# Two transformer blocks on eight Trainium2 cores: the FFN's end interleaved with its norm, the output product through four half tiles, reloads moved to SyncE

## The chip, the cores and the metric

The kernel runs on the 8 NeuronCores of one Trainium2 chip, each with its own TensorE (PE), VectorE (DVE), ScalarE (ACT), GpSimd (POOL) and SyncE (SP). The metric is the device time in microseconds of the slowest core. Three runs of the kernel before gave 1775.81, 1776.04 and 1777.44 us, so the median is 1776.04 us.

## What is computed

Two blocks over a sequence of 1024 tokens, model width 1024, in fp32. The first block is a token mixer (a short convolution beside a chunked recurrence, its heads normed) with an output product, then an RMS norm with a residual, a gated FFN of width 2816 with a causal convolution of three taps, and again a norm with a residual. The second block opens with a norm and a wide input product. Cut to what the change touches:

```python
mix = concat([y_a, y_b], -1) @ w_out              # output product
h = x + rms_norm(mix, post_mix_g)
f = causal_dwconv(rms_norm(h, pre_ffn_g) @ w_up, ffn_conv_w) + ffn_conv_b
gate, up = split(f, 2)
ffn = (gelu(gate) * up) @ w_down                  # FFN
h = h + rms_norm(ffn, post_ffn_g)                 # the FFN's norm
z = rms_norm(h, g_mix) @ w_in_2                   # second block's input product
```

## The kernel before

Activations lie with channels on the 128 partitions, 8 tiles of 128 channels (m or k = 0 to 7), and tokens along the free axis, T = 1024, in two halves b of HT = 512 columns. Every engine has its own hand-written order of instructions, and semaphores tie them. PSUM is four tensors `ps[0]` to `ps[3]` of 1024 columns, each of two halves.

**Weights in units.** A product with weights runs in three terms, high by high, high by low, low by high. A unit is 128x1024 of weights: SP loads it into `w_raw[n % 2]` (`load`), ACT or POOL makes its rounded high part `w_hi[n % 2]` (`weight_high` on ACT for units in `ACT_HIGHS`, else `copy` on POOL), POOL its low part `w_lo[n % 2]` (`split`, which then raises `w_ready`), and PE uses it and raises `w_used`. A split of unit n waits until unit n - 2 is used up (`w_used` at n - 1). A triple below means the three matmuls of one 128x128 block on 512 columns.

**Chunk loop (about 349 to 545 us).** The recurrence goes through 16 chunks of 64 tokens. In each, PE makes z, DVE copies it (`copied`), PE makes u, DVE copies, PE makes the state s. The operands of four chunks at a time come back from DRAM by `chunks_reload(g)` on SP. `keep_off(g)` on DVE masks one of them (`w_all`) and stands at the start of chunks 1, 5 and 9; PE needs its result in chunks 2, 6 and 10 (`off_first`). `first_reload` on SP loads quarter 0, waits, loads the gates' weights `g2`, waits until u of chunk 0 is done, and then loads quarter 1. Between the stages PE fills in parts of the output product for the convolution's half of its inputs (`jobs`), whose sums go through `o_st` to DRAM (`o_scr`).

**Output product (545 to about 616 us).** ACT reloads those sums into `o1`, issues the residual input `h`, norms the heads of the second half of tokens (`squares`, `factors`, `normed_hi`) together with DVE (`head_norm`, `normed_lo`). PE makes for b = 0, 1 and m = 0 to 7 a tile of 12 matmuls in `ps[m % 2]`, half b, and from m = 2 waits until DVE has added tile m - 2 to `o1` (`summed`).

**FFN.** 22 pairs of up units (`up1`); the convolution on DVE, the GELU on ACT; every two pairs a `joint_down`. The last two are done by `last_down(p, m, b)`: four tiles of p = 20 in both halves early, then for b = 0 and 1 the rest, each tile added by DVE (`last_sum`). The sum of squares over channels for the norm is `half_sum(q, b, m)`: ACT squares a half tile into one of four slots (`half_square`), and PE sums it by a matrix of ones in fp32. For the FFN's output (q = 2) all of b = 0 stands among the tiles of b = 1, and all of b = 1 after them. Then ACT forms the factor (`half_root`: Ln, Exp), DVE scales and adds to h (`residual`), ACT makes the high part (`high`) and DVE the low part (`low`) of the next input. `first_units` runs the next product's first two units by halves with the half sums of h (q = 3) between, and `in2` the other nine.

Of the kernel before, what the change touches and what calls it, by code (L numbers as in the profile page):

```python
# [132 lines left out]

INVERSE_HIGHS = range(CONV1 + 6, UNITS_IN1)
ACT_HIGHS = (0, 1) + tuple(INVERSE_HIGHS) + tuple(range(U_FFN1 + 2, U_IN2))

# [41 lines left out]
def build_program(nc, x_in, p_in, weights, params, consts, dists, w2_in, a2_in, g2_in, eye_in, own_w, gain_in, out):  # L178
    ctx = ExitStack()
    with ctx:  # L180
# [114 lines left out]
        f_lo = at("f_lo", [P, FB, T], A4 + 12, F32R)  # L295
        fpg = at("fpg", [P, T + 2], A4 + 24)
# [201 lines left out]
        LAST_TILES = (ps[2], ps[3], ps[0], ps[1])  # L498
# [10 lines left out]
        def _(sp):  # L509
# [21 lines left out]
            def first_reload():  # L531
# [6 lines left out]
                conv_half(0)  # L538
                sp.wait_ge(*d_sh.at(14, "mix"))
                sp.dma_start(g2[:], g2_in).then_inc(g2_in_sem, 16)  # L540
                sp.wait_ge(*p_r.at(0, "u", 1))
                chunks_reload(1)
# [12 lines left out]
            for i in range(1, UNITS // 2):  # L555
                for s in range(2):
# [8 lines left out]
                    if 2 * i + s == U_OUT1 + 6:  # L565
                        chunks_reload(3)
                        sp.dma_start(dist[:], dists).then_inc(dist_in, 16)

# [15 lines left out]
        def _(pool):  # L584
# [5 lines left out]
            def split(n, s, it):  # L590

                pool.wait_ge(w_landed[s], 16 * it + 16)
                pool.wait_ge(w_used, n - 1)
                if n in ACT_HIGHS:
                    pool.wait_ge(a_wh.sem, ACT_HIGHS.index(n) + 1)
                else:
                    copy(w_hi[s][:], w_raw[s][:]).then_inc(*l_hi.inc("hi"))
                    pool.wait_ge(l_hi.sem, l_hi.emitted)
                nc.gpsimd.tensor_tensor(w_lo[s][:], w_raw[s][:], w_hi[s][:].bitcast(F32), ALU.subtract).then_inc(w_ready, 1)  # L599
# [15 lines left out]
        def _(pe):  # L615
# [346 lines left out]
            def half_sum(q, b, m):  # L962

                pe.wait_ge(half_sq, KT * (2 * q + b) + m + 1)
                if m == 0:
                    pe.wait_ge(*(a_gl.at(2 * NP - 1, "ln"), (half_var, b + 1), d_f_last.at(KT - 1, "add"), d_f_last.at(KT * b + KT - 1, "add"))[q])
                mm(ps[1 + b][:, 0:HT] if q == 2 else ps[3][:, HALVES[b]], ptile("ones"), half_tile[m % 4], start=m == 0, stop=m == KT - 1).then_inc(half_added, 1)  # L967

            for b in range(2):

                for m in range(KT):
                    n = U_OUT1 + KT + b * KT // 2 + m // 2
                    pe.wait_ge(w_ready, n + 1)
                    if m > 1:
                        pe.wait_ge(*d_o1.at(KT * b + m - 2, "add"))
                    for k in range(NP):
                        if m == 0:
                            pe.wait_ge(*d_gl.at(NP * b + k, "lo"))
                        for j, (w, x) in enumerate(((w_hi, m1_hi), (w_hi, m1_lo), (w_lo, m1_hi))):
                            ins = mm(ps[m % 2][:, HALVES[b]], w[n % 2][:, NP * (m % 2) + k, :], x[:, k, HALVES[b]],  # L980
# [60 lines left out]
            def last_down(p, m, b):  # L1041
# [3 lines left out]
                for q, (w, x) in enumerate(((w_hi, f_hi), (w_hi, f_lo), (w_lo, f_hi))):  # L1045
                    ins = mm(LAST_TILES[m % 4][:, HALVES[b]], w[n % 2][:, m, :], x[:, p % FB, HALVES[b]], start=not last and q == 0,  # L1046
# [5 lines left out]
            for m in range(4):  # L1052
# [1659 lines left out]
```

## Time and profile before

| | core 2 (slowest) | core 0 |
|---|---|---|
| span, us | 1789.8 | 1762.5 |
| mean granted TensorE clock | 0.969 | 0.985 |
| PE busy in the span, us | 1706.2 | |
| DVE, ACT, POOL busy, us | 1039.0, 540.8, 425.6 | |

The profiled execution took 1791.91 us, its slowest core's span being 1789.8 us; the median of the three timed runs is 1776.04 us. A core's busy time counts an instruction from its start to its end, and a matmul that starts before the last one has drained counts as two in count but not in time, so the spacing of starts tells what PE could do: triples that follow one another start every 0.68 us. L980 is the output product, L967 `half_sum`, L1046 `last_down`, L1027 the first two units after a norm, L1080 `in2`, L1519 `keep_off`, L1611, L1761 and L1635, L1640 the DVE adds and `residual`.

### The profile page before, as it was taken

The page shows a single profiled execution, that of the slowest core. Times are in us where ns is not written, and L with a number is a line of the kernel's source. Part 1 is how long each engine was busy: PE and PEld are TensorE (multiplying, and loading weights), DVE is VectorE, ACT ScalarE, POOL GpSimd, SP SyncE. Part 2 cuts the span into 40 slices and gives each one's busy share as a digit, 9 for nine tenths or more (in the row PEclk, how much of TensorE's full clock was granted, in tenths as well). Part 3 has the DMA queues.
Part 4 walks back from the last instruction along what each step waited for, and adds up shares of the span by engine and source line. Part 5 has one row for each costly group of instructions (what it writes and reads, how often), then busy time and mean ns, then how long its engine had stood idle before and what let it go on. Part 6 is the DMA issues. An engine that isn't in the chain of part 4 may idle for free.

```text
span 1789.8 us, 24663 instructions; the slowest of 8 cores (1761.0 to 1789.8 us)
## 1 busy us (share of the span) xinstructions
PE 1706.2 (95%) x10670; PEld 1318.4 (74%) x10670; DVE 1039.0 (58%) x1099; ACT 540.8 (30%) x705; POOL 425.6 (24%) x170
## 2 busy tenths in 40 slices
PE   7999999969897999999999999999999899999998
PEld 5777788857675658888888888888887477666675
DVE  5566789523355477575575575575575653233784
ACT  5443311223352352111111111111111650033674
POOL 2443332322323502222222222222221244100000
PEclk9999999989998888899999999999999999999999
DMA  6123343443416501111111111111111012493893
GB/s 190 37 89 100 94 154 106 130 126 124 124 62 188 153 12 48 48 47 48 47 48 48 47 48 49 54 48 51 47 48 36 24 37 81 123 341 115 294 332 126
DMA packets 77594, 175.61 MB, mean 98 GB/s; under 512 B 26408, under 2 KB 32936, under 8 KB 77488
## 3 DMA queue, kind: packets, MB, share of 16 engines
q1 hardware_dynamic: 43312, 137.44, 24.1%
q10 hardware_dynamic: 34176, 36.61, 6.7%
q8 instruction: 84, 1.38, 0.3%
q14 instruction: 22, 0.18, 0.0%
HBM read 154.07 MB, written 19.92 MB: 97 GB/s over the span
## 4 chain that ended last, share of the span: by engine, by line
PE 86%; DVE 5%; DMA 4%; ACT 2%; issue 1%; POOL 1%; SPq 0%; ACTq 0%; DVEq 0%; POOLq 0%
PE ps L626 41%; PE ps L1010 12%; PE ps L1080 4%; PE ps L1251 4%; PE ps L837 3%; PE ps L741 2%; PE ps L967 2%; PE ps L1027 2%; PE ps L1113 2%; PE ps L1127 2%; PE ps L980 2%; PE ps L648 1%; PE ps L683 1%; DMA o<-o_scr 1%; PE ps L1046 1%
## 5 line engine op out<-in xcount | busy, mean ns | idle before, releaser
L599 POOL TENSOR_TENSOR w_lo<-w_raw,w_hi 128x1024 fp32r<-128x1024 f32 x118 | 297.7, 2523 | 653.8 <-ACT w_hi L2155 650.2
L626 PE MATMUL ps<-u_hi,w_hi 128*128 128x512 f32 x1072 | 339.5, 398 | 12.2 <-DVE w_lo L1335 10.7
L626 PE MATMUL ps<-u_lo,w_hi 128*128 128x512 f32 x1072 | 333.9, 393 | 0.0
L626 PE MATMUL ps<-u_hi,w_lo 128*128 128x512 f32 x1072 | 333.5, 393 | 0.0
L626 PEld LDWEIGHTS ps<-u_hi,w_hi 128*128 128x128 f32 x1072 | 203.4, 190 | 60.4 <-DVE w_lo L1335 10.7
L626 PEld LDWEIGHTS ps<-u_lo,w_hi 128*128 128x128 f32 x1072 | 203.9, 190 | 42.7
L626 PEld LDWEIGHTS ps<-u_hi,w_lo 128*128 128x128 f32 x1072 | 203.9, 190 | 42.7
L588 POOL TENSOR_TENSOR w_hi<-w_raw,cst 128x1024 fp32r<-128x1024 f32 x46 | 118.9, 2585 | 426.2 <-PE ps L626 147.7
L2155 ACT ACTIVATE w_hi<-w_raw 128x1024 fp32r<-128x1024 f32 x72 | 76.2, 1058 | 341.3 <-PE ps L626 248.7
L1699 DVE TENSOR_TENSOR o<-o,ps 128x1024 f32<-128x1024 f32 x72 | 87.6, 1217 | 45.5 <-PE ps L1010 45.0
L1010 PE MATMUL ps<-f_hi,w_hi 128*128 128x512 f32 x320 | 100.8, 396 | 0.1
L1010 PE MATMUL ps<-f_lo,w_hi 128*128 128x512 f32 x320 | 99.9, 394 | 0.0
L1010 PE MATMUL ps<-f_hi,w_lo 128*128 128x512 f32 x320 | 99.8, 394 | 0.0
L1704 DVE TENSOR_TENSOR fpg<-ps,rs 128x1024 f32<-128x1024 f32 x22 | 27.0, 1226 | 103.0 <-PE ps L626 102.9
L1335 DVE TENSOR_TENSOR own_lo<-ring,own_hi 128x1024 fp32r<-128x1024 f32 x64 | 75.2, 1221 | 15.4 <-ACT own_hi L2474 13.6
L1708 DVE TENSOR_TENSOR fpu<-ps,rs 128x1024 f32<-128x1024 f32 x22 | 27.0, 1226 | 87.6 <-PE ps L626 87.6
L2375 ACT ACTIVATE f_hi<-sq 128x1024 fp32r<-128x1024 f32 x21 | 22.3, 1061 | 177.0 <-DVE sq L1750 177.0
L1010 PEld LDWEIGHTS ps<-f_hi,w_hi 128*128 128x128 f32 x320 | 60.4, 191 | 15.6 <-DVE o L1699 3.5
L1010 PEld LDWEIGHTS ps<-f_lo,w_hi 128*128 128x128 f32 x320 | 61.1, 191 | 12.8
L1010 PEld LDWEIGHTS ps<-f_hi,w_lo 128*128 128x128 f32 x320 | 61.0, 191 | 12.8
L2474 ACT ACTIVATE own_hi<-ring 128x1024 fp32r<-128x1024 f32 x64 | 65.8, 1056 | 14.3 <-PE ps L1251 14.3
L1679 DVE TENSOR_SCALAR sums<-fpg,par 128x1024 f32<-128x1024 f32 x22 | 63.3, 2879 | 0.8
(365 smaller groups left out, 2909.8 us busy)
## 6 DMA issues: line engine op xcount, KB each, us to landing
w_raw<-weights SPq DMA_DIRECT2D x120, 512.0 KB, 3.7
ring<-own_weights SPq DMA_DIRECT2D x114, 512.0 KB, 11.4
x<-xT SPq DMA_DIRECT2D x8, 512.0 KB, 12.3
o_scr<-o_st ACTq DMA_DIRECT2D x16, 256.0 KB, 2.8
o<-o_scr ACTq DMA_DIRECT2D x2, 2048.0 KB, 21.2
h<-xT ACTq DMA_DIRECT2D x8, 512.0 KB, 9.3
bon_scr<-q ACTq DMA_DIRECT2D x4, 512.0 KB, 2.7
kap_scr<-k_st ACTq DMA_DIRECT2D x4, 512.0 KB, 2.8
```

Source lines behind the costliest of these rows:

```text
L588: return nc.gpsimd.tensor_tensor(dst, src, ones, ALU.mult)
L599: nc.gpsimd.tensor_tensor(w_lo[s][:], w_raw[s][:], w_hi[s][:].bitcast(F32), ALU.subtract).then_inc(w_ready, 1)
L626: ins = mm(acc[:, c], w[s][:, k, :], x[:, c], start=start and j == 0, stop=stop and j == 2)
L837: ins = mm(ps[1][:, HT:], w[n % 2][:, NP * (j % 2) + k, :], x[b][:, k, :], start=k + q == 0, stop=k == NP - 1 and q == 2)
L1010: ins = mm(ps[2 + m % 2][:, c], w[u % 2][:, 4 * t + g, :], x[:, b, c], start=t + q == 0, stop=t == 1 and q == 2)
L1080: ins = mm(ps[j % 2][:, c], w[n % 2][:, k, :], x[:, k, c], start=k == 0 and q == 0, stop=k == KT - 1 and q == 2)
L1251: ins = mm(acc[:, c], x[:, k, :], w[:, c], start=first and k + j == 0, stop=last and k == KT - 1 and j == 2)
L1335: return V.tensor_tensor(dst, src, hi.bitcast(F32), ALU.subtract)
L1679: V.tensor_scalar(dst[:], src[:, 2:], par[:, bass.ds(tile_ + fc + 4 * NF1, 1)], par[:, bass.ds(tile_ + PAR["ffn_conv_b"], 1)], ALU.mult, A ...
L1699: V.tensor_tensor(o1[:, m, :], o1[:, m, :], ps[2 + m % 2][:], ALU.add).then_inc(*d_fa.inc(f"add{m}"))
L2155: A(w_hi[n % 2][:], w_raw[n % 2][:], ACT.Copy).then_inc(*a_wh.inc("hi"))
L2474: A(own_hi[n % HB][:], ring[n % RING][:], ACT.Copy).then_inc(*a_wh.inc("hi"))
```

## The change

Four edits that are made together.

1. Chunk loop: quarter 1 is reloaded when z of chunk 0 is done, ahead of the load of `g2`; `keep_off` moves from the start of chunks 1, 5, 9 to their end.
2. Output product: a tile goes to one of four halves (`out1_bank`) and waits for the add of tile m - 4. The reload of the sums and of x is issued by SP, between loads of weights; the first half of the sums two weight loads ahead of the second. ACT makes the high parts of four units, and loads the Ln table ahead of its use.
3. FFN's end: the weights of its last unit go into a free third of `f_hi` and `f_lo`, so they can be split while the last pair of up units runs, and the two units after it can be split two units sooner; ACT makes their high parts.
4. FFN's norm: 7 early triples instead of 8; `half_sum` of b = 0 starts two tiles after the tile it sums, b = 1's three tiles after; five of the eight `residual(0, m)` stand between the adds of b = 1, each behind the add; ACT loads tables ahead (`next_table`). The first two units of the input product run side by side with the rest of the half sums between (`first_units_in2`); unit 2 goes to `ps[2]`, and the transposes of h (`turn8`) come behind it.

```diff
+OUT1_HIGHS = range(U_OUT1 + KT + 2, U_OUT1 + KT + 6)
-ACT_HIGHS = (0, 1) + tuple(INVERSE_HIGHS) + tuple(range(U_FFN1 + 2, U_IN2))
+ACT_HIGHS = (0, 1) + tuple(INVERSE_HIGHS) + tuple(OUT1_HIGHS) + tuple(range(U_FFN1 + 2, U_IN2 + 2))
+        spare = (NF1 - 3) % FB
+        def weights_at(n):
+            if n == U_IN2 - 1:
+                return [f[:, spare, :].rearrange("p (k m) -> p k m", m=P) for f in (f_hi, f_lo)]
+            b = (n + (n >= U_IN2)) % 2
+            return w_hi[b], w_lo[b]
+        def weights_free(n):
+            return n - {U_IN2 - 1: 3, U_IN2: 2, U_IN2 + 1: 2}.get(n, 1)
-        LAST_TILES = (ps[2], ps[3], ps[0], ps[1])
+        LAST_BANKS = (((2, 0), (3, 0), (0, 0), (1, 0)) * 2,
+                      ((3, 1), (0, 1), (2, 1), (2, 0), (3, 0), (1, 0), (2, 0), (3, 0)))
+        LAST_AFTER = (None,) * 4 + (0, 1, 2, 3), (None,) * 3 + (4, 5, 7, KT + 3, KT + 4)
+        LAST_EARLY = ((0, 0, "add6"), (1, 2, "add6"), (0, 1, "add7"), (1, 0, "add7"), (0, 2, "evg"), (1, 1, "evg"), (0, 3, "evu"))
...
@@ SP
                 conv_half(0)
+                sp.wait_ge(*p_r.at(0, "z", 0))
+                chunks_reload(1)
                 sp.wait_ge(*d_sh.at(14, "mix"))
                 sp.dma_start(g2[:], g2_in).then_inc(g2_in_sem, 16)
-                sp.wait_ge(*p_r.at(0, "u", 1))
-                chunks_reload(1)
+            def sums_reload(b):
+                for q in range(2):
+                    sp.wait_ge(o_out[q], 16 * KT)
+                sp.wait_ge(*d_gl.at(NP - 1, "lo"))
+                sp.dma_start(o1[:, :, HALVES[b]], o_scr[:, :, HALVES[b]].rearrange("m p t -> p m t")).then_inc(o_in[b], 16)
...
+                    if 2 * i + s in (U_OUT1 + KT + 2, U_OUT1 + KT + 4):
+                        sums_reload((2 * i + s - U_OUT1 - KT - 2) // 2)
+                    if 2 * i + s == U_OUT1 + KT + 7:
+                        x_reload()
@@ PE, output product
-                    if m > 1:
-                        pe.wait_ge(*d_o1.at(KT * b + m - 2, "add"))
+                    if KT * b + m > 3:
+                        pe.wait_ge(*d_o1.at(KT * b + m - 4, "add"))
@@ PE, FFN's end
+                    if b == 0 and m > 1:
+                        half_sum(2, 0, m - 2)
+                    if b and m < 2:
+                        half_sum(2, 0, KT - 2 + m)
+                    if b and m > 2:
+                        half_sum(2, 1, m - 3)
@@ PE, first_units_in2
+                block(0, 0, 0)
+                for m in (5, 6):
+                    half_sum(2, 1, m)
+                block(0, 0, 1)
+                half_sum(2, 1, 7)
+                block(0, 0, 2)
+                for k in range(3):
+                    block(1, 0, k)
+                for k in range(3, KT):
+                    for j in range(2):
+                        block(j, 0, k)
+                    half_sum(3, 0, k - 3)
+                for k in range(KT):
+                    for j in range(2):
+                        block(j, 1, k)
+                    if 0 < k < 4:
+                        half_sum(3, 0, k + 4)
+                    if k >= 4:
+                        half_sum(3, 1, k - 4)
+                for m in range(4, KT):
+                    half_sum(3, 1, m)
@@ ACT, output product
+            for i in range(NP):
+                squares(1, i)
+            next_table()
             factors(1, range(NP))
+            weight_high(OUT1_HIGHS[0])
+            normed_hi(1, 0)
+            normed_hi(1, 1)
+            weight_high(OUT1_HIGHS[1])
+            for i in (2, 3):
                 normed_hi(1, i)
+            for n in OUT1_HIGHS[2:]:
+                weight_high(n)
```

## Rows read from the trace of the kernel before

**Rows 1.** Spans and mean granted clocks of two cores.
```profile
core 0: 1762.5 us, clock 0.985
core 2: 1789.8 us, clock 0.969
```

**Rows 2.** Waits of PE, core 2: us in total, times, longest.
```profile
PE ps L980 <- DVE o L1611: 13.6, 3, 8.1
PE ps L760 <- DVE z_m L1579: 10.3, 1, 10.3
```

**Rows 3.** Chunk loop, timelines, core 2: start, duration, operation, [idle before].
```profile
354.42 0.29 DVE L1579 COPY z_m<-ps 128x128 f32<-128x128 f32 x1 [2.58 <-PE ps L741]
...
373.82 1.23 DVE L1519 TENSOR_TENSOR w_all<-w_all,cst 128x1024 f32<-128x1024 f32 x1 [11.34 <-DMA w_all<-wall_scr]
...
361.01 0.43 SPq L526 DMA_DIRECT2D kap_r<-kap_scr  x1
...
375.31 0.48 PE L760 MATMUL ps<-kap_r,kv 64*64 64x128 f32 x2 [10.34 <-DVE z_m L1579]
```

**Rows 4.** Output product, timelines of core 0: PE, ACT and its queue, DVE.
```profile
557.12 0.76 PE L980 MATMUL ps<-m_hi,w_hi 128*128 128x512 f32 x1 [7.72 <-DVE o L1611]
...
578.12 0.76 PE L980 MATMUL ps<-m_hi,w_hi 128*128 128x512 f32 x1 [3.94 <-DVE o L1611]
...
540.11 4.50 ACTq L2309 DMA_DIRECT2D o<-o_scr  x1
...
544.64 1.28 ACT L2244 ACT_TABLE_LOAD   x1 [2.91 <-issue]
...
550.33 2.12 DVE L1538 TENSOR_TENSOR gn_t<-gn_t 128x512 f32<-128x512 f32 x1 [10.26 <-ACT gn_t L2247]
```

**Rows 5.** Chain that ended last, core 0, output product: start, us, what.
```profile
578.12 8.44 PE ps L980 x24
```

**Rows 6.** Tile `o`, core 0: landing of the two halves' reloads.
```profile
DMA to landing us min/median/max: 16.5/19.4/22.4
```

**Rows 7.** FFN's end, timelines, core 2: DVE, POOL, PE.
```profile
1366.10 2.70 DVE L1718 TENSOR_SCALAR sq<-fpu,par 128x512 f32<-128x512 f32 x1
...
1371.09 0.54 DVE L1718 TENSOR_SCALAR sq<-fpu,par 128x512 f32<-128x512 f32 x1
...
1366.13 2.39 POOL L599 TENSOR_TENSOR w_lo<-w_raw,w_hi 128x1024 fp32r<-128x1024 f32 x1 [8.49 <-ACT w_hi L2155]
...
1364.64 0.39 PE L1046 MATMUL ps<-f_hi,w_hi 128*128 128x512 f32 x1
...
1373.17 0.47 PE L1046 MATMUL ps<-f_hi,w_hi 128*128 128x512 f32 x1 [2.93 <-DVE f_lo L1335]
```

**Rows 8.** Chain that ended last, core 2, in the FFN's norm.
```profile
1405.12 2.72 DVE h L1640
...
1427.35 0.70 PE ps L1027 x3
1428.06 0.86 PE ps L967 x2
```

**Rows 9.** Norm and input product, timelines, core 2: PE, then DVE, then POOL.
```profile
1409.21 2.08 PE L967 MATMUL ps<-sums,cst 128*128 128x512 f32 x2 [3.21 <-ACT sums L2323]
...
1452.91 0.71 PE L1080 MATMUL ps<-u_hi,w_hi 128*128 128x512 f32 x2
...
1431.10 0.75 DVE L1336 SCALAR_TENSOR_TENSOR u_lo<-h,par,u_hi 128x512 fp32r<-128x512 f32 x1
...
1433.15 0.75 DVE L1336 SCALAR_TENSOR_TENSOR u_lo<-h,par,u_hi 128x512 fp32r<-128x512 f32 x1
...
1446.11 2.39 POOL L588 TENSOR_TENSOR w_hi<-w_raw,cst 128x1024 fp32r<-128x1024 f32 x1 [38.82 <-PE ps L1027]
```

**Rows 10.** The same 60 us of the FFN, core 0, then core 2: PE first; PEclk third from last.
```profile
680.00:740.00 60.00, 59.99 (x265) 49.38 (x264) 36.27 (x27) 9.56 (x10) 12.00 (x5) 1.00 0.15 52
...
680.00:740.00 60.00, 60.00 (x230) 49.96 (x229) 42.12 (x29) 11.02 (x12) 12.87 (x5) 0.81 0.15 44
```

## What the change was predicted to do

> **What bounds the kernel now.** I read the page first. PE is busy for 1706 of 1789.8 us, so nearly all of the time is PE's own work, which this change leaves as it is: no matmul is added or dropped. What can be won is where PE stands still, or runs at its lower clock after standing still. Second, the list of PE's waits: the two longest stalls after the start are one of 10.3 us in the chunk loop and three, 13.6 us in all, in the output product [rows 2]. Third, the spans of the cores: core 2, which is the slowest, ran at a lower granted clock than core 0 for part of the time [rows 1, 10]. A stretch where PE waits costs the same on both. I take the chunk loop and the FFN's end from core 2, and the output product from core 0, because there core 2's clock is the lower one. Fourth, the timelines around each of the three places.
>
> **Part 1, the chunk loop.** PE stands for 10.34 us before u of chunk 1, since DVE can't copy z while it waits at `keep_off` for the quarter's last piece [rows 3]. The quarter's first transfer was issued at 361.01. Its new release, z of chunk 0, is there when DVE copies z, at 354.42, so it goes out 6.6 us sooner, and by the same 12.8 us to the mask (373.82 less 361.01) it is there at 367.2. The mask now stands behind chunk 1's last work on DVE. Without the stall PE starts u of chunk 1 at 365.0, and u, gate products and s take some 5 us and DVE's steps behind them 1 us more, so DVE comes to the mask at about 371.5: 4 us of cover. PE needs it only behind 24 matmuls of `jobs` (24 by 0.23 = 5.5 us), so the mask's 1.23 us is hidden here. Added costs: `g2` now queues behind the quarter. Both together are the same bytes as before, so by the same 12.8 us they are down by about 367.2, and PE asks for `g2` at about 367: 0 to 1 us. In chunks 6 and 10 the mask has only 6 matmuls (1.4 us) of cover on PE against 1.23 us plus the ops ahead of it: 0 to 1 us for the two. SP's queue holds nothing urgent behind the two reloads (the next weights are used after 14 us or more). Behind the stall PE runs at its lower level of 1.2 GHz for some 3 us; that goes too, about +1. Sum: 10.3 + 1 - 1 - 1 = 9.3; I take 9.0, with bounds of 5 (the quarter is no faster and `g2` is late) and 11.
>
> **Part 2, the output product (core 0).** Today tile 2 waits 7.72 us for the add of tile 0, which waits on the reload of the sums and on DVE's first head norm; two more waits, the last of 3.94 us, follow because DVE does four head norms between the adds [rows 4]. What moves:
> - ACT's queue no longer issues the reloads. Its second issue took 4.50 us and held the Ln back by 2.91 us, and the Ln table (1.28 us) is loaded ahead [rows 4]. The first factor can be there 3 to 4 us sooner than 550.33. But DVE's next two steps read the reloaded bonus and gate, which I can't see landing before 550, so I give this 2.5 us only: first norm done at about 554 and not 556.3.
> - The first half of the sums goes out with the second held back by two weight loads. It landed 16.5 us after its issue with the other half in flight [rows 6]; alone I expect 14 to 16, so about 554.
> - PE has four tiles instead of two before it needs an add. It stood from 549.4 (557.12 less 7.72) [rows 4]; two more tiles, 24 matmuls by 0.23 (a third of a triple of 0.69 [rows 8]), keep it until 554.9. So the wait of 7.72 us shrinks to 0 to 1.
> - Then DVE sets the pace: three norms of four steps, four low parts and seven adds, 23 ops on 128x512 by 0.54 to 0.75 as such ops take alone in rows 7 and 9 (mean 0.65: 14.9), and one POOL low part in the middle, which holds DVE for 2.4 as at 1366.10 [rows 7]: 17.3 us, to about 571. The high part for b = 1's first unit stands behind the last `normed_hi` on ACT, so it is made from about 569 to 570, and POOL's low part (2.39) is done at 572.4. This is the new wait: PE can do tile 7 once DVE has added tile 3, half-way through (about 565), is through with b = 0 at 567.5 and stands 4.9 us.
> Tile 0 of b = 1 then starts at 572.5, takes 2.7 us and 2.9 more for the lower clock (behind the wait of 3.94 two tiles take 8.44 where 24 by 0.23 would be 5.5 [rows 5]) and ends at 578.1. Before it ended at 578.12 + 8.44 = 586.56. Gain 8.5. Behind it the order is as before; the x reload goes out at about 575 instead of 579, so it isn't late. I take 8.5. Bounds: 11.4 without the dip of the clock, 3 if the reloads stay as slow as 16.5 to 22.4 us and the weights of the unit behind them are late by as much as their queue holds.
>
> **Part 3 and 4, FFN's end and norm (core 2).** From the first early triple at 1364.64 to `in2` at 1452.91 are 88.3 us [rows 7, 9]. PE's own work there is 64 triples (32 of `last_down`, 32 of the first two units) by 0.69 and 32 half sums by 0.86 [rows 8]: 44.2 + 27.5 = 71.7. So 16.6 us are waits, low clock and the transposes. After the change I find these:
> - Before `f_lo`: DVE's first tap took 2.70 us beside POOL's low part of the last unit where the same form alone takes 0.54 [rows 7]. The split now runs right behind the GELU, from about 1363.1 to 1365.5, beside an add out of PSUM that isn't held. `f_lo` comes 2.16 us sooner, at 1371.0; seven early triples end at 1369.5. Wait 1.5.
> - `half_sum(2, 0, 0)` is asked for three triples (2.1) later, but DVE first finishes the other half (four steps of 0.54 to 0.75 and a wait for ACT), then adds, then ACT squares: about 4.3. Wait 2.2.
> - `half_sum(2, 1, 7)`: the high part of the second unit on ACT is followed by POOL's low part, which falls among the residuals and holds one of them as at 1405.12 (2.72 for 0.69) [rows 8]. Wait 1.8.
> - `half_sum(3, 0, 0)` stands behind the second factor on ACT. Wait 1.0.
> - In between DVE needs 2.05 us for a tile (1431.10 to 1433.15 [rows 9]), PE two triples and a half sum, 2.24: PE is the slower one, so no wait. That is what goes: the 14 us from the last half sum of b = 0 to the first triple, with the wait of 3.21 us among them [rows 9].
> - Unit 2's split starts when unit 0 is used up, 2.39 each for high and low [rows 9]: 4.9 against PE's 0.69 + 5 by 0.86 = 5.0. Wait 0 to 0.3. The transposes fall into the wait for unit 4's weights that is there anyway.
> Sum of waits 6.8; 16.6 - 6.8 = 9.8. A dip of the clock, as behind the 2.93 us today, would take 1.6: 8.2. I take the middle, 9.0; bounds 2 (eight half sums each wait about 1 us for their squares) and 14 (all waits but the first two go).
>
> **Sum.** 9.0 + 8.5 + 9.0 = 26.5 us. The profiled execution took 1791.9 us (span 1789.8 and 2.1 around it): 1765.4. The parts are waits and not shares, so the median of 1776.0 becomes 1749.5.
>
> **Rivals.** (a) *The reloads collide.* On SP the half of the sums stands ahead of the weights of units 11 and 13, and it runs beside the bonus and gate; they come 4 us later and part 2 gives 3: 1755. For it: 16.5 us for 2 MB says that the engines are full. Against: half of the bytes are held back. The Trainium skill, "DMA: Bandwidth & Descriptors", section "Issuing engines are not separate DMA queues", says that transfers started by different engines share the same 16 DMA engines and interleave, so that moving an issue only saves the issuing engine's time. By it the reload itself isn't a bit faster, and only ACT's 2.91 us and the order count. (b) *The norm waits for its squares.* Half sums stand among tiles, each wants add, square and sum in turn, and each is late by 0.5 to 1 us; parts 3 and 4 give 3: 1755. Against: the slack is two triples and a half sum, 2.2 us, for steps of about 1.9. (c) *The chunk loop gives 3*, since `g2` or the masks of chunks 6 and 10 take the wait's place: 1755. (d) Two of these at once: 1761. (e) *Slower:* core 2 had a granted clock of 0.81 where core 0 had 1.00, 230 matmuls against 265 in 60 us, 13% less [rows 10], and its span is 27.3 us longer in all [rows 1]. If a PE with fewer pauses brings the slowest core into that state for 270 us more, it costs 35 us (0.13 by 270): 1784. It decides from about 230 us on (0.13 by 230 = 30, which is the forecast's gain and 0.2%). For it: the stages around are PE's densest. Against: the FFN on core 0 is as dense as can be and ran at 1.00.
>
> **Chances.** Forecast 0.60 (its own range 1742 to 1757), (a) 0.13, (b) 0.09, (c) 0.06, (d) 0.05, within 0.2% 0.03, (e) 0.04. The range leaves out a little below 1740 and some 0.09 above 1762, so 1740 to 1762 holds 8 in 10 or a bit more. A measurement of this kernel tells 0.2% (3.6 us) from no change; faster 0.93, same 0.03, slower 0.04.
>
> **What would show it.** PE's wait for z_m at chunk 1 gone and the mask done before chunk 2. In the output product no wait of over 1 us before tile 4, one of about 5 us for POOL's `w_lo` before b = 1, and ACT's Ln without an issue wait. At the FFN's end a first tap of 0.54 us, a wait of about 1.5 us, no gap between the last half sum of b = 0 and the next triple, and about 79 us from the first early triple to `in2`. Wrong would be: waits of L967 for ACT at most half sums, a wait for `g2`, or DMA releasers in the output product.

## The result and the profile after

The kernel after takes 1756.88 us (median of five runs), the kernel before, on the same chip, 1777.44 us: the ratio is 0.9882, with a 95% interval of 0.9869 to 0.9896. The gain is thus about 20.6 us where 26.5 were forecast. The profiled execution took 1758.06 us.

By stage, from the first instruction of one PE line to the first of the next, as the mean of the eight cores:

| stage | before | after | gained | forecast |
|---|---|---|---|---|
| chunk loop (first transposition to first output product), us | 199.7 | 196.8 | 3.0 | 9.0 |
| output product (to first half sum) | 43.0 | 36.7 | 6.3 | 8.5 |
| FFN's end and norm (first early triple to `in2`) | 87.9 | 78.8 | 9.1 | 9.0 |

The FFN between them takes the same on the cores that kept their clock (754.2 to 754.4, then 754.4 to 754.7 us). The three sum to 18.4 us. The 2.2 us to 20.6 I don't place: the stages are means of one profiled execution, and the metric is the slowest core's.

The cores after, which answer to [rows 1]: span and mean granted clock.

```profile
core 0: 1752.1 us, clock 0.992
core 2: 1746.0 us, clock 0.990
core 7: 1755.6 us, clock 0.988
```

The waits of PE after. First core 2 from 345 to 378 us, around chunks 0 to 2; there the kernel before had the wait of 10.3 us for z_m [rows 2, 3]. L792, L825 are PE's products and transpositions of a chunk (L741, L774 before).

```profile
PE ps L792 <- issue: 1.8, 1, 1.8
PE ps L825 <- ACT inv_all L2302: 1.6, 2, 1.2
PE ps L825 <- issue: 1.0, 1, 1.0
```

Then core 0 in the output product, 540 to 592 us, where three waits for `o` stood before:

```profile
PE ps L1031 <- POOL w_lo L650: 4.8, 1, 4.8
PE ps L1031 <- DVE o L1705: 2.4, 1, 2.4
```

And core 2 at the FFN's end and norm (1325 to 1425 us):

```profile
PE ps L1018 <- ACT sq L2422: 4.2, 3, 1.7
PE ps L1098 <- DVE f_lo L1430: 1.5, 1, 1.5
```

The waits that the change aimed at are gone or shrunk. In the chunk loop two waits for nothing that the profile shows ("issue") have come. Core 2's chunk loop in stretches of five microseconds shows where its time went, first before. Columns: stretch, length, busy time (and instructions) of PE, PEld, DVE, ACT, POOL; then granted clock, DMA share, GB/s.

```profile
355.00:360.00 5.00, 4.43 (x150) 4.32 (x149) 1.95 (x5) 2.35 (x5) 0.00 (x0) 0.80 0.02 3
360.00:365.00 5.00, 3.76 (x164) 3.26 (x158) 1.94 (x6) 3.21 (x7) 0.00 (x0) 1.00 0.36 121
365.00:370.00 5.00, 0.00 (x0) 0.00 (x0) 0.00 (x0) 2.04 (x4) 4.50 (x1) 0.73 1.00 260
370.00:375.00 5.00, 0.00 (x0) 0.00 (x0) 1.18 (x2) 0.00 (x0) 0.00 (x0) 0.50 0.93 248
375.00:380.00 5.00, 4.69 (x51) 3.54 (x52) 1.50 (x6) 0.00 (x0) 0.00 (x0) 0.50 0.02 7
```

The same after:

```profile
355.00:360.00 5.00, 3.44 (x130) 3.09 (x125) 2.59 (x6) 2.14 (x5) 0.00 (x0) 1.00 0.99 297
360.00:365.00 5.00, 3.03 (x112) 2.88 (x116) 1.45 (x5) 2.87 (x6) 0.00 (x0) 0.70 0.98 258
365.00:370.00 5.00, 3.99 (x76) 3.69 (x70) 0.96 (x4) 2.20 (x4) 4.51 (x1) 0.50 0.20 75
370.00:375.00 5.00, 5.00 (x86) 3.00 (x87) 1.34 (x6) 0.63 (x3) 0.00 (x0) 0.77 0.00 0
```

Before, the reload's ten microseconds (DMA share 1.00 and 0.93) fell where PE had no instruction at all. After, the same bytes move from 353.69 on, under PE's densest stretch: PE is busy for 3.44 and 3.03 of 5 us at a DMA share of 0.99 and 0.98, though no engine holds it, and then it runs at 1.2 GHz for about 10 of the 15 us from 360 on (granted clock 0.70, 0.50 and 0.77, where 0.50 is this level). From the loop's start to 4 us behind the first gate product, the cores after have 3.8 us of issue waits on average (2.8 to 5.3); before it was 0.7 (0 to 2.1).

At the output product the timeline of core 0 shows DVE, the first add and PE's first matmuls behind each wait; it answers to [rows 4].

```profile
545.41 1.28 ACT L2250 ACT_TABLE_LOAD   x1
...
551.20 0.69 DVE L1633 TENSOR_TENSOR gn_t<-gn_t 128x512 f32<-128x512 f32 x1 [6.93 <-ACT gn_t L2348]
...
556.51 0.83 DVE L1639 TENSOR_TENSOR gn_t<-gn_t,bon 128x512 f32<-128x512 f32 x1 [4.04 <-DMA gate<-gate_scr]
...
560.09 0.69 DVE L1705 TENSOR_TENSOR o<-o,ps 128x512 f32<-128x512 f32 x1 [2.03 <-DMA o<-o_scr]
...
560.93 0.47 PE L1031 MATMUL ps<-m_hi,w_hi 128*128 128x512 f32 x1 [2.41 <-DVE o L1705]
...
578.92 0.74 PE L1031 MATMUL ps<-m_hi,w_hi 128*128 128x512 f32 x1 [4.76 <-POOL w_lo L650]
```

The table load is ahead of its use and without an issue wait. But DVE stood 4.0 us for the gate's landing in the middle of its first head norm and then 2.0 us for the sums.

At the FFN's end, core 2, the stage as one window, first before (1364.6 to 1452.9 us), with the columns as above:

```profile
1364.60:1452.90 88.30, 78.83 (x265) 50.40 (x265) 56.97 (x77) 46.63 (x71) 17.35 (x8) 0.94 0.07 20
```

and after (1331.8 to 1410.5 us):

```profile
1331.80:1410.50 78.70, 72.96 (x258) 47.73 (x256) 52.33 (x75) 41.99 (x65) 10.99 (x6) 1.00 0.06 21
```

PE's idle time went from 9.5 to 5.7 us (length less busy), 3.7 less, and the granted clock from 0.94 to 1.00, which is 0.06 by 88.3 or 5.3 us. Together that is 9.0 of the 9.6 us that core 2 gained.

### The profile page after: what moved, and what is told of

It reads as the page before. It is cut to its first block, busy times and chain, and to the rows that moved or that the text cites. A ratio compares the mean times of both kernels' runs of the same rounds, so it can differ in the third digit from the quotient of the medians.

```text
span 1755.6 us, 24673 instructions; the slowest of 8 cores (1745.6 to 1755.6 us)
## 1 busy us (share of the span) xinstructions
PE 1682.6 (96%) x10670; PEld 1302.3 (74%) x10670; DVE 1024.0 (58%) x1099; ACT 546.4 (31%) x715; POOL 410.4 (23%) x164
## 4 chain that ended last, share of the span: by engine, by line
PE 84%; DVE 6%; DMA 4%; ACT 2%; issue 2%; POOL 1%; SPq 0%; ACTq 0%; DVEq 0%; POOLq 0%
PE ps L677 40%; PE ps L1061 13%; PE ps L1134 4%; PE ps L1346 4%; PE ps L888 3%; PE ps L792 2%; PE ps L1208 2%; PE ps L1018 2%; PE ps L1222 2%; PE ps L699 1%; PE ps L1031 1%; PE ps L825 1%; DMA o<-o_scr 1%; PE ps L1156 1%; DVE own_lo L1430 1%
## 5 line engine op out<-in xcount | busy, mean ns | idle before, releaser
L636 POOL TENSOR_TENSOR w_hi<-w_raw,cst 128x1024 fp32r<-128x1024 f32 x40 | 103.2, 2581 | 357.3 <-PE ps L677 148.2
L2256 ACT ACTIVATE w_hi<-w_raw 128x1024 fp32r<-128x1024 f32 x77 | 81.3, 1057 | 323.4 <-PE ps L677 203.9
L2466 ACT ACTIVATE sums<-sums 128x1024 f32<-128x1024 f32 x22 | 23.3, 1061 | 125.6 <-DVE sums L1783 125.6
```

Of the source, the lines that this page charges most:

```text
L636: return nc.gpsimd.tensor_tensor(dst, src, ones, ALU.mult)
L2256: A(weights_at(n)[0][:], w_raw[n % 2][:], ACT.Copy).then_inc(*a_wh.inc("hi"))
```

## The experiments

The question is where 6 of the chunk loop's 9 us and 2 of the output product's 8.5 went. The theory for the first (A) is that a reload under way keeps PE short of instructions, and that before it did so in the shade of the wait that was removed. Rivals are named with each run. Each kernel was timed against the kernel before on the same chip. The figures of a stage are means of the eight cores as above. "Issue waits" are those of PE in the chunk loop, in two parts: early, up to 4 us behind the first gate product, and late, from there to the first output product. The first gate product itself moves: it starts 28.8 us behind the loop's start before, 24.6 after, and 18.1 to 18.8 in mask_alone and the kernels whose names begin with late and high. There the second quarter's reload falls under "late", so between such kernels only the sum of the two parts can be compared.

| kernel | ratio to before (95% interval) | chunk loop, us | issue waits early + late | output product |
|---|---|---|---|---|
| before | | 199.7 | 0.7 + 4.6 | 43.0 |
| after | 0.9882 (0.9869 to 0.9896) | 196.8 | 3.8 + 5.8 | 36.7 |
| chunk_alone | 0.9986 (0.9950 to 1.0021) | 198.3 | 4.3 + 5.8 | 42.8 |
| out_alone | 0.9957 (0.9941 to 0.9972) | 200.1 | 0.4 + 5.5 | 36.8 |
| chunk_undone | 0.9902 (0.9887 to 0.9918) | 202.0 | 0.8 + 6.5 | 36.4 |
| extra_transfer | 1.0034 (1.0022 to 1.0045) | 205.8 | 0.8 + 8.6 | 42.7 |
| extra_long_rows | 1.0041 (1.0019 to 1.0062) | 209.5 | 0.8 + 10.6 | 42.8 |
| mask_alone | 0.9965 (0.9953 to 0.9978) | 193.7 | 0.3 + 8.3 | 43.1 |
| paced | 0.9884 (0.9864 to 0.9904) | 192.4 | 0.4 + 1.5 | 36.7 |
| out_split | 0.9874 (0.9855 to 0.9894) | 198.0 | 4.5 + 6.7 | 35.1 |
| late_reload | 0.9853 (0.9808 to 0.9898) | 193.0 | 0.5 + 8.0 | 36.7 |
| late_paced | 0.9835 (0.9796 to 0.9874) | 190.8 | 0.8 + 5.7 | 36.5 |
| late_pairs_split | 0.9808 (0.9763 to 0.9852) | 187.5 | 0.5 + 4.3 | 35.0 |
| high_earlier | 0.9808 (0.9794 to 0.9822) | 186.5 | 0.7 + 3.5 | 30.7 |

A single profiled loop varies: with the same code in it, before and out_alone have 199.7 and 200.1 and chunk_undone 202.0 us, after and out_split 196.8 and 198.0. A difference of under 2 us between two loops says nothing. The cores of one execution differ by more: 186.5 to 200.8 us in mask_alone.

### The edits one by one

**chunk_alone**, the kernel before with the chunk loop's edit:

```diff
+                sp.wait_ge(*p_r.at(0, "z", 0))
+                chunks_reload(1)
                 sp.wait_ge(*d_sh.at(14, "mix"))
                 sp.dma_start(g2[:], g2_in).then_inc(g2_in_sem, 16)
-                sp.wait_ge(*p_r.at(0, "u", 1))
-                chunks_reload(1)
...
             for c in range(NCH):
-                if c and c % (NCH // GR) == 1 and c < NCH - NCH // GR:
-                    keep_off(c // (NCH // GR) + 1)
...
                     masked_pairs(c + 1, 1)
+                if c and c % (NCH // GR) == 1 and c < NCH - NCH // GR:
+                    keep_off(c // (NCH // GR) + 1)
                 gn_slot(c, 4)
```

> The kernel before with the chunk loop's edit alone: the second quarter's reload released by z of chunk 0, g2 behind it, the mask behind chunk 1's last work. The prediction gave this edit 9.0 us; in the changed kernel the loop (first transposition to first output product, mean of the eight cores) went from 199.7 to 196.8 us only. Theory A: PE's own instruction supply stands still while the reload fills the DMA engines. Before, this fell under the 10 us wait for z_m; now it lies open. Then the edit alone gives the same 2 to 4 us, and PE shows 3 to 5 us of issue waits between the first transposition and the gate products, where the kernel before has 0 to 2. Theory B: the other edits disturb the loop (the code of the later stages moved), and the edit alone gives 8 to 10 us. Theory C: the stretch of lower clock behind the pauses eats the gain; then issue waits are as before and the granted clock between 360 and 375 us is low.

Its ratio of 0.9986 can't be told from 1. The loop takes 198.3 us instead of 199.7, and the early issue waits are 4.3 us. The edit is worth little by itself, and theory B is out: it isn't the neighbouring edits that spoil it. The issue waits of theory A are there. The low clock of theory C is there as well, behind the issue waits and not in place of them.

**out_alone**, the kernel before with the output product's edit (that part of the diff above).

> The kernel before with the output product's edit alone (four half tiles, reloads on SyncE, high parts of four units on ScalarE). In the changed kernel the stage (first output product to first half sum) is 36.4 to 37.5 us where it was 42 to 43.4. Theory A: the edit stands for itself and gives 6 to 7 us with the same waits, 2.4 to 3 us for the sums' reload and 4.8 us for POOL's low part. Theory B: the stage was shorter because the chunk loop's end had changed too; alone it gives under 4 us or over 8.

The stage went from 43.0 to 36.8 us, as in the kernel after, and the kernel is 0.43% or 7.6 us faster (5.0 to 10.5). Theory A.

**chunk_undone**, the kernel after with `first_reload` and `keep_off` as before.

> The changed kernel with the chunk loop's edit undone. Theory A: it is 2 to 4 us slower than the changed kernel, near 1760 us, and the time less that of the kernel with the output product's edit alone is the FFN's end and norm, 9 to 10 us. Theory B (edits disturb each other): 8 to 10 us slower, near 1766.

It is 0.98% or 17.4 us faster than the kernel before, 3.5 less than the kernel after by the two ratios; their intervals overlap. 17.4 less the 7.6 of out_alone leaves 9.8 us for the FFN's end and norm, and that stage gained 9.1. So the edits add within the noise, and most of the shortfall lies in the chunk loop.

### What the reload does to PE

**extra_transfer**, the kernel before with four more transfers that nobody needs, in a quiet stretch:

```diff
+                    if 2 * i + s == U_OUT1 + 5:
+                        for x, src in enumerate((kap_scr, bet_scr)):
+                            for y in range(2):
+                                sp.dma_start(extra_scr[x][:, :, 256 * y:256 * y + 256], src[:, :, 256 * y:256 * y + 256]).then_inc(extra_out, 16)
```

> The kernel before, and one load more: four transfers of 512 KB with rows of 1 KB (2 MB, as a quarter has) from the scratch of kap and bet to a scratch that nobody reads, issued on SyncE at about 414 us, where the DMA engines are quiet and nothing waits for a transfer. Theory A (PE's instructions come late while transfers fill the DMA engines): 2 to 4 us slower, and between 412 and 430 us PE has one to three issue waits of 1 to 3 us that the kernel before hasn't there. Theory B (issue waits come with the chunk's own work, whatever the DMA does): no difference, within 0.5 us. The conv half that is queued behind it on SyncE at 429 us isn't late in either case.

The loop got 6.0 us longer (205.8 against 199.7) and the kernel 0.34%, again 6.0 us. (The transfers hold 2 MB; a quarter is 1.5 MB, two of 512 KB and two of 256.) Core 1, before and with them. First the kernel before, 410 to 440 us:

```profile
410.00:420.00 10.00, 10.00 (x289) 8.55 (x287) 3.93 (x14) 3.33 (x10) 4.75 (x2) 1.00 0.33 108
420.00:430.00 10.00, 10.00 (x228) 7.73 (x227) 4.30 (x12) 3.60 (x10) 0.00 (x0) 1.00 0.08 29
430.00:440.00 10.00, 10.00 (x291) 8.27 (x293) 3.08 (x10) 3.54 (x11) 4.75 (x2) 1.00 0.62 170
```

Then with the transfers, the same windows:

```profile
410.00:420.00 10.00, 10.00 (x257) 7.78 (x255) 3.08 (x10) 2.97 (x8) 4.75 (x2) 1.00 0.16 56
420.00:430.00 10.00, 7.75 (x249) 6.53 (x248) 3.87 (x11) 3.21 (x9) 0.00 (x0) 1.00 0.72 113
430.00:440.00 10.00, 6.93 (x93) 4.96 (x92) 1.80 (x6) 1.04 (x3) 0.00 (x0) 0.81 0.65 181
```

its waits of PE from 380 to 470 us:

```profile
PE ps L746 <- issue: 8.1, 3, 4.5
PE ps L779 <- issue: 3.2, 2, 2.2
```

and SyncE's issues:

```profile
420.29 1.18 SPq L567 DMA_DIRECT2D extra_scr<-kap_scr  x2
421.52 5.91 SPq L567 DMA_DIRECT2D extra_scr<-bet_scr  x2
```

PE's 20 us from 420 on had no pause before and have 5.3 us now, and nothing in the program waits for these transfers. On this core the issue waits between 380 and 470 us are 11.3 us instead of 4.8.
```profile
q1 hardware_dynamic: 3182, 3.52, 41.5%
q10 hardware_dynamic: 720, 1.31, 9.2%
q8 instruction: 7, 0.11, 1.3%
```

These packets tell what PE waits for. In the loop of the kernel before, core 2 has 35 of them, of 16384 bytes each, and PE starts 8326 matmuls and weight loads there, about 240 to a packet. The time of each packet is in the traces, so every issue wait can be set beside them. On core 2 of the kernel after, the wait that ends at 360.77 us follows a packet that was through at 359.02, and the one that ends at 366.95 a packet that was through at 365.58. On core 1 of extra_transfer, PE stands from 425.36 to 427.61 us, and a packet goes from 425.11 to 426.31; it stands from 433.84 to 436.92, and a packet goes from 434.63 to 435.58. In the chunk loops of all fourteen kernels, on eight cores each, there are 492 issue waits, and 485 of them end 0.95 to 1.9 us (1.4 in the median) behind the end of such a packet. Of the 1266 waits that the profile puts down to something else, 9% do. So an issue wait is, almost without exception, a wait for a block of instructions.

The Trainium skill, "Runtime: NRT & Kernel Launch", section "Instruction fetch mechanics", says that an engine's sequencer fetches blocks of 16 KiB, 256 instructions, through its own DMA queue ahead of use, and that the cost is mostly hidden. The packet size and the count per packet agree. "Mostly hidden" doesn't hold here, under a reload.

**extra_long_rows**, the same with four contiguous transfers of 512 KB:

```diff
-                        for x, src in enumerate((kap_scr, bet_scr)):
-                            for y in range(2):
-                                sp.dma_start(extra_scr[x][:, :, 256 * y:256 * y + 256], src[:, :, 256 * y:256 * y + 256]).then_inc(extra_out, 16)
+                        for i4 in range(NP):
+                            sp.dma_start(extra_scr[0][i4], kap_scr[i4]).then_inc(extra_out, 16)
```

> The kernel before with 2 MB of extra transfers at the same place as in the run that cost 6.0 us in the chunk loop (205.8 us instead of 199.7), but whole pairs of the scratch of kap, contiguous on both sides, instead of rows of 1 KB. If the number of descriptors is what delays PE's instructions, it costs 1 to 3 us; if the bytes are (or the time in which the engines are busy with as many bytes), 5 to 7 us again.

The loop takes 209.5 us, 9.8 more than before; the ratio of the whole, 1.0041, isn't told from that of the run above. Fewer and longer rows don't help, so it isn't the number of rows. Whether long ones are worse stays open.

**paced**, the kernel after with the transfers of every quarter held apart:

```diff
-                for dst, src in ((kap, kap_scr), (bet, bet_scr)):
+                for k, (dst, src) in enumerate(((kap, kap_scr), (bet, bet_scr))):
+                    if k:
+                        sp.wait_ge(chunks_in[g], 16 * k)
...
                 for hh in range(2):
+                    sp.wait_ge(chunks_in[g], 16 * (2 + hh))
```

> The changed kernel, with the four transfers of each quarter's reload held apart: SyncE issues each once the one before has landed, so that at most 512 KB of a quarter are under way. The bytes are the same. Theory A1 (PE's instruction fetch stands behind the bytes that are queued on the engines): issue waits at the three reloads fall to below half and the loop gets 3 to 6 us shorter, about 191 to 194 us. Theory A2 (the fetch only gets its share of busy engines, however many transfers are queued): issue waits as before within 1 us, and the quarter lands 2 to 4 us later, at no cost or up to 2 us.

Issue waits fell from 9.5 to 2.0 us, by the same bytes. In their place PE waits for two late landings, on core 2:

```profile
PE ps L909 <- DMA g<-g2p: 6.6, 1, 6.6
PE ps L828 <- DMA w_all<-wall_scr: 5.6, 1, 5.6
```

The first is `g2`, which queues behind a second quarter that now takes 12 us from its first issue to its last. The second is quarter 0, and PE waits for it ahead of the loop's first transposition, 4.6 to 8.0 us on every core, so it isn't in the 192.4 us. That fits with a kernel that as a whole is no faster than after (0.9884 against 0.9882), though its loop is 4.4 us shorter. Theory A1 for the supply.

### Which half of the chunk loop's edit is the good one

**mask_alone**: only `keep_off` moves; the reload is released by u of chunk 0 as before, behind `g2`.

> The kernel before with only the mask moved behind chunk 1's last work on VectorE; the reload keeps its old release, so it lands at about 374 us on core 2. The mask would be asked for at about 371. If the supply of instructions is what costs (theory A): PE's 10 us wait for z_m is gone, issue waits of 3 to 5 us stand in its place, and one of 1 to 3 us for the mask's landing joins them; the first transposition to the first output product takes 197 to 200 us, thus 0 to 2 us gained. If the sooner release carried the edit (theory D), nothing is gained or it is slower.

Every theory was wrong on the size. The loop takes 193.7 us, 6.0 less than before and 4.6 less than with both halves of the edit; the kernel is 0.35% faster than before. The wait for z_m is gone with the mask's move, and the mask itself, whose quarter is loaded no sooner, holds DVE for only 1.8 us more. The timeline of core 2:

```profile
373.41 1.23 DVE L1519 TENSOR_TENSOR w_all<-w_all,cst 128x1024 f32<-128x1024 f32 x1 [1.83 <-DMA w_all<-wall_scr]
```

By the loops, the sooner release costs most of what was gained. By whole kernels that isn't shown: 0.9965 and chunk_alone's 0.9986 lie within each other's intervals.

**late_reload**, the kernel after with that half undone:

```diff
-                sp.wait_ge(*p_r.at(0, "z", 0))
-                chunks_reload(1)
                 sp.wait_ge(*d_sh.at(14, "mix"))
                 sp.dma_start(g2[:], g2_in).then_inc(g2_in_sem, 16)
+                sp.wait_ge(*p_r.at(0, "u", 1))
+                chunks_reload(1)
```

> The changed kernel with only the release of the second quarter put back: g2 first, then the quarter, released by u of chunk 0; the mask stays at its new place. Moving the mask alone on the kernel before gave a loop of 193.7 us, the full edit 198.3 and 196.8. Theory E (the sooner reload costs more than it gives, since g2 queues behind it and the gate products and jobs that hang on g2 start 5 to 7 us later in the loop): the loop takes 192.5 to 194.5 us, and the kernel is 2 to 4 us faster than the changed kernel, near 1753.5. Theory F (the sooner reload is neutral and the difference was noise in the profiled loops): 196 to 197.5 us and no difference.

193.0 us, 3.7 less than in the kernel after; the whole is at 0.9853, whose wide interval holds the 0.9882 of after. The first gate product comes 18.1 us behind the loop's start and not 24.6. Not for `g2`: no core of the kernel after waits for it. The windows over the loop's first part (means of eight cores, from the loop's start) tell why:

```
                 10 to 20 us: idle, clock, DMA     20 to 30 us: idle, clock, DMA
before           5.16, 0.96, 0.62                  6.01, 0.52, 0.47
after            4.35, 0.83, 0.96                  1.09, 0.71, 0.03
late_reload      2.24, 1.00, 0.64                  3.33, 0.83, 0.57
```

Idle time is about the same, 5.4 and 5.6 us. What differs is the clock: (1 - 0.83) and (1 - 0.71) of ten microseconds each are 4.6 us after, 1.7 with the late reload. That is 2.9 of the 3.7 us. The issue waits differ little. Over the loop's first 35 us, the mean of eight cores is, in us:

| kernel | release of quarter 1 | issue waits | lost to the lower clock |
|---|---|---|---|
| before | late | 0.7 | 6.0 |
| after | sooner | 3.8 | 5.1 |
| chunk_alone | sooner | 4.3 | 5.6 |
| mask_alone | late | 3.7 | 2.4 |
| late_reload | late | 3.4 | 2.1 |

So issue waits of 3.4 to 4.3 us come with either release, once the wait for z_m is gone: the reload then lies under work wherever it falls. What the sooner release adds is some 3 us of lower clock.

In core 2's rows above, PE starts 112 to 130 matmuls and about as many weight loads in 5 us where the sooner reload falls. In the same rows of late_reload these 5 us are free of transfers, and the reload falls in a stretch of fewer instructions:

```profile
355.00:360.00 5.00, 4.43 (x192) 4.26 (x186) 2.67 (x6) 2.35 (x5) 0.00 (x0) 1.00 0.01 3
360.00:365.00 5.00, 3.04 (x149) 2.71 (x142) 2.09 (x8) 3.64 (x8) 0.14 (x1) 1.00 0.42 134
365.00:370.00 5.00, 3.38 (x54) 2.22 (x54) 1.05 (x3) 1.71 (x3) 4.37 (x1) 1.00 1.07 283
```

### Towards a faster kernel

**late_paced**, the same with each transfer of the third and fourth quarter held until the one before has landed.

> The same, and of the third and fourth quarter each transfer is issued once the one before has landed. With all four quarters paced, PE's issue waits behind the gate products' start fell from 5.8 to 1.5 us and the loop to 192.4 us, although the first two quarters and g2 then came late (waits of 3.5 to 5.6 us for w_all and 5.0 to 6.6 us for g2). Theory A1 (the fetch of PE's instructions stands behind the transfers queued on the engines): the issue waits from 380 us on fall by 4 to 5 us against the kernel without pacing, nothing waits for the quarters, and the loop takes 187 to 190 us. Theory A2 (the issue waits only moved under the new waits for DMA): 192 us or more.

Late issue waits 5.7 us instead of 8.0, and the loop 190.8 instead of 193.0. It falls short of the expected 4 to 5 us: some 3 of the 8.0 us are those of the second quarter, which isn't paced here. The loop is just above the expected 187 to 190 us. From 40 to 70 us behind the loop's start, where the third and its pacing lie, PE's idle time fell from 2.5 to 0.4 us.

**late_pairs_split** adds pairs for the second quarter and the split below.

```diff
                 for hh in range(2):
+                    if g > 1 or g == 1 and hh == 0:
+                        sp.wait_ge(chunks_in[g], 16 * (2 + hh))
```

> The same once more, with two additions. The second quarter goes in two pairs, w_all once kap and bet have landed: the issue waits between 360 and 375 us, some 3 us, fall by 1 to 2 us, but the mask is 0 to 3 us late; the loop changes by -1 to +2 us. The first half of the sums goes in two transfers as in the run that took the output product from 36.7 to 35.1 us: 35.1 us again. In all 1747 to 1750 us if both pacing and splitting hold, 1752 or more if the gains don't add.

1746.22 us, a little below the expected 1747 to 1750. The loop takes 187.5 us, 3.3 less where -1 to +2 had been expected: in the stretch from 20 to 30 us idle time fell from 3.6 to 1.4 us against late_paced, and the clock rose from 0.81 to 0.98.

**out_split**, the kernel after with the first half of the sums in two transfers of four tiles:

```diff
-                sp.dma_start(o1[:, :, HALVES[b]], o_scr[:, :, HALVES[b]].rearrange("m p t -> p m t")).then_inc(o_in[b], 16)
+                b, tiles = ((0, slice(0, KT // 2)), (0, slice(KT // 2, KT)), (1, slice(0, KT)))[j]
+                sp.dma_start(o1[:, tiles, HALVES[b]], o_scr[tiles, :, HALVES[b]].rearrange("m p t -> p m t")).then_inc(o_in[j], 16)
```

> The changed kernel with the first half of the sums fetched in two transfers of four tiles, the second behind the weights of the next unit; the bytes are the same. In the changed kernel on core 0 VectorE waited 4.0 us for the gate and then 2.0 us for the sums, and PE 2.4 us for the first add, with some 3 us of lower clock behind it. If the sharing of the DMA engines is what kept the output product at 36.7 us (rival a of the prediction), the first four tiles and the gate land 2 to 4 us sooner and the stage takes 33 to 35.5 us. If VectorE's own order is the limit (its four head norms), it stays within 0.5 us of 36.7.

35.1 us on average, 1.6 less. DVE waits for the gate still (3.0 to 5.3 us by core), but no longer for the sums, and PE's two waits for `o` are 0.8 to 1.5 us at their longest. So the late landing of the sums had cost this part. Whether other transfers made it late or its own 2 MB did isn't separated. The rest of the stage is the 4.7 to 4.8 us for POOL's low part, on every core.

**high_earlier**, on top of late_pairs_split:

```diff
-            for i in (2, 3):
-                normed_hi(1, i)
-            for n in OUT1_HIGHS[2:]:
-                weight_high(n)
+            normed_hi(1, 2)
+            weight_high(OUT1_HIGHS[2])
+            normed_hi(1, 3)
+            weight_high(OUT1_HIGHS[3])
```

> The fastest kernel so far (the changed kernel with the late, paced reload and the split sums), with one step of ScalarE's order changed: the high part of the weights for the second half's first unit is made ahead of the last head norm's high part and not behind it. The prediction named this wait (4.9 us for POOL's w_lo) and put it on that order; it is there in every run (4.7 to 4.8 us). If so, ScalarE makes the part at about 559.5 where it was 563.7, POOL's low part is done 4 us sooner, beside VectorE's last head norm, of which it holds one step by up to 2.3 us; the wait falls to below 1 us, a wait of 0 to 2 us for the last low part of m1 takes its place, and the stage takes 32 to 33.5 us instead of 35.0: 1743 to 1744. If VectorE's last norm is what really ends there, the stage stays within 0.7 us of 35.0.

The stage takes 30.7 us, 4.3 less and better than the expected 32 to 33.5. The waits of PE on core 0:

```profile
PE ps L1036 <- DVE m_lo L1435: 1.5, 2, 0.8
PE ps L1036 <- DVE o L1710: 1.2, 2, 0.9
PE ps L1036 <- POOL w_lo L655: 0.8, 2, 0.4
```

and POOL's low part beside DVE's last norm, one step of which takes 2.50 us instead of 0.55:

```profile
552.26 2.87 POOL L655 TENSOR_TENSOR w_lo<-w_raw,w_hi 128x1024 fp32r<-128x1024 f32 x1 [3.52 <-ACT w_hi L2261]
552.91 2.50 DVE L1640 TENSOR_SCALAR gn_t<-gn_t,par 128x512 f32<-128x512 f32 x1
```

With that the kernel takes 1742.55 us, 1.92% less than before and 13 to 14 us less than the kernel after. It has the lowest time of all; its ratio is that of late_pairs_split, whose interval is wide.

## Why the prediction held, and where it did not

The time lay in the range (1740 to 1762) and the sign was right, 7.4 us above the forecast of 1749.5. Part by part:

**Part 1, the chunk loop: 3.0 us, not 9.0 and below the bound of 5.** The step that failed is the sum "10.3 + 1 - 1 - 1", which lacks a term. The wait for z_m went, the mask was done before chunk 2, and `g2` was waited for on no core, all as said. But the wait of 10.3 us had been covering a reload. The prediction moved that reload by 6.6 us into PE's densest stretch and priced it at nothing but its landing time. Two terms were wrong. With the wait gone, the second quarter's reload costs about 3 us in issue waits (from 0.7 to between 3.4 and 4.3), whichever release it has; the prediction has no term for that. And of the clock it says "that goes too, about +1": over the whole loop the low clock took 9.0 us before and 9.4 after, so that the term came out as -0.4; with the late release it takes 5.5 us. PE's idle time in the loop fell from 25.0 to 19.8 us, by 5.2, where 10.3 less 2 were forecast. A row of before could have told: core 0 reloads its third and fourth quarters from 391 and from 433 us, and within 20 us of them PE has 2.2 and 2.0 us of issue waits; it is busy for 7.84 us from 390 to 400 at a DMA share of 0.93 and for 9.93 to 10.00 in each of the next three stretches at shares of 0.16 to 0.25. Rival (c) has the size of what happened, 3 us, but by another mechanism. Extra_transfer, paced and the times of the instruction packets name the right one. In the profiled loops of mask_alone and late_reload the edit's two halves work against each other: the mask's move is worth about 6 us, the sooner reload costs about 4. The times of whole kernels point the same way, by 4 to 5 us, but their intervals overlap.

**Part 2, the output product: 6.3 us, not 8.5, within the bounds.** The named new wait came as worked out, 4.8 us where 4.9 were forecast. Two sizes were off. DVE's first head norm was to end "at about 554" and the sums to land then; the gate held it until 556.51 and the sums landed at 560 (17 us after their issue, not 14 to 16), so "shrinks to 0 to 1" became 2.4 us with low clock behind it. That looks like rival (a) in part: the reloads collide, and splitting one gave 1.6 us back. The statement of the Trainium skill cited beside it, that transfers of different engines share the 16 DMA engines, fits the trace: the gate's reload was issued by ACT and the others by SP, and the DMA share is 1.03 to 1.07 from 545 to 565 us on core 0.

**Parts 3 and 4, the FFN's end and norm: 9.1 us, forecast 9.0.** The first tap takes 0.55 us, the wait for `f_lo` is 1.5 as said, and the other waits are 1.7, 1.2 and 1.3 where 2.2, 1.8 and 1.0 were put down; core 2 has 5.7 us in all, not 6.8. The clock did not dip at all (1.00). By the prediction's own sum that would be 16.6 less 5.7, or 10.9 us, and core 2 gained 9.6; so that the middle of its two cases met the mean so closely is partly luck. Rival (b), the norm waiting for its squares at most half sums, did not happen: three waits.

**The slower case** (e) did not show: core 2's clock of 0.81 in the FFN [rows 10] belonged to that one execution; its mean after is 0.990.

## What to carry to other kernels

A long wait can be paying for something that happens in its shade. Before taking it away, list what runs under it, transfers too, and ask what they cost once the engine is at work. Many small matmuls need many instructions, and these are moved by DMA packets as the data are. If PE shows waits for nothing, look whether each ends just behind a packet of the instruction queue; if so, put the reload beside long instructions, or hold its transfers apart.

When two edits remove one wait, run each alone. Here moving the mask was enough, and by the profiled loops the other edit took most of it back.

## What the runs showed of the hardware

Transfers that no instruction waits for made PE slower: with 2 MB the loop was 6.0 us longer in one form and 9.8 us in another (0.34% and 0.41% of the whole), with waits that the profile puts down to nothing. Of 492 such waits in the chunk loops, 485 ended 0.95 to 1.9 us behind a 16 KB packet of the instruction queue. The same bytes, each transfer issued only when the last had landed, brought these waits from 9.5 to 2.0 us. How much of a pause is lost again depends on what follows: with idle times of 5.4 and 5.6 us the clock's loss was 4.6 and 1.7 us, the larger one with the pauses scattered between work. And a POOL subtraction of 128x1024 (2.87 us) stretched the DVE instruction beside it from 0.55 to 2.50 us.
